# The value projection of an attention layer turned round: transposed with 512 moving columns, copied out, and transposed back by TensorE

### What is the reference?

```python
proj = x @ w_in[l] + b_in[l]
a, gt = proj[..., :c1], proj[..., c1:c2]
q, k, v = proj[..., c2:c3], proj[..., c3:c4], proj[..., c4:]
conv_out = conformer_conv(a, gt, w_dw[l], ln_conv_g[l], ln_conv_b[l])
attn_out = swa_gqa_sinks(q, k, v, sinks[l])
mix = jnp.concatenate([conv_out, attn_out], axis=-1) @ w_out[l] + b_out[l]
x = layer_norm(ALPHA * x + mix, ln_mix_g[l], ln_mix_b[l])
ffn = hier_moe(x, ...)            # 32 experts, two for each token
x = layer_norm(ALPHA * x + ffn, ln_ffn_g[l], ln_ffn_b[l])
```

### What was edited?

The v tile is projected like q and k: the 128 weight columns are held still and 512 tokens move past them, so that the result in `PR[1]` is v transposed. ScalarE copies it to SBUF, into `pT`, a tile that is free at that time. TensorE transposes it back in four pieces of 128 by 128, into another bank, `PR[2]`, and VectorE adds the bias from there. The transposes stand behind the first eighth of the output projection, ahead of the first scores; TensorE's wait for `v_ready` stands one piece later than it stood. To make room for the two new semaphores, the sixteen loads of the last stage share eight semaphores in place of sixteen, and the second eight of them each wait for a load of the first eight.

```diff
-        f_in = [sem(f"f_in{i}") for i in range(NT)]
+        f_in = [sem(f"f_in{i}") for i in range(NT // 2)]
...
             for t in range(NT):
-                sp.dma_start(fin[:, t, :], sum_t[t]).then_inc(f_in[t], 16)
+                if t >= NT // 2:
+                    sp.wait_ge(f_in[t - NT // 2], 16)
+                sp.dma_start(fin[:, t, :], sum_t[t]).then_inc(f_in[t % (NT // 2)], 16)
...
             def v_tile(c):
                 pe.wait_ge(S["qk_ready"], 5 * c + 2)
-                w = tile(c, NW - 1)
+                project(c, PR[1][:, :], NW - 1).then_inc(S["v_done"], 1)
+
+            def v_transposes(c):
+                pe.wait_ge(S["vT_ready"], c + 1)
                 for j in range(TT):
-                    cols_j = slice(j * P, (j + 1) * P)
-                    for k in range(KD):
-                        for i, (a, b_) in enumerate(((xTh, k), (xTh, KD + k), (xTl, k))):
-                            m = pe.matmul(PR[1][:, cols_j], a[:, k, cols_j], w[:, b_, :],
-                                          start=(k == 0 and i == 0), stop=(k == KD - 1 and i == 2))
-                m.then_inc(S["v_done"], 1)
+                    m = pe.transpose(PR[2][:, j * P:(j + 1) * P], pT[:, j, :], ident[:, :])
+                m.then_inc(S["vtr_done"], 1)
...
                 out_half(c - 1, 0)
+                v_transposes(c)
                 scores(c, 0)
...
                 x_transposes(c + 1, 0)
-                pe.wait_ge(S["v_ready"], c + 1)
                 out_half(c - 1, 1)
...
                 scores(c, 1)
+                pe.wait_ge(S["v_ready"], c + 1)
                 out_half(c - 1, 2)
...
+            def vT_evac(c):
+                act.wait_ge(S["v_done"], c + 1)
+                act.copy(pT[:, :, :], PR[1][:, :].rearrange("p (j n) -> p j n", j=TT)).then_inc(S["vT_ready"], 1)
...
             def v_evac(c):
-                dve.wait_ge(S["v_done"], c + 1)
-                if not (isinstance(c, int) and c == 0):
+                dve.wait_ge(S["vtr_done"], c + 1)
+                if c:
                     dve.wait_ge(S["halo_kv"], 2 * c)
-                src = PR[1][:, :].rearrange("p (j n) -> p j n", j=TT)
+                src = PR[2][:, :].rearrange("p (j n) -> p j n", j=TT)
```

More of the change, by code:

```diff
@@ L280, in build @@
             "var_done", "cv_sum", "cv_ready", "cpw_ready", "dg_ready", "bc_done", "crs_ready", "un_ready",
-            "mixc_ready", "q_done", "qk_ready", "v_done", "v_ready", "s_done", "sm_st", "sm_neg", "p_ready",
+            "mixc_ready", "q_done", "qk_ready", "v_done", "vT_ready", "vtr_done", "v_ready", "s_done", "sm_st", "sm_neg", "p_ready",
             "es_ready", "pn_ready", "ptr_done", "pT_ready", "pv_done", "o_ready", "halo_kv", "o_done",
@@ L993, in last_period @@
                 out_half(c - 1, 0)
+                v_transposes(c)
                 scores(c, 0)
+                out_half(c - 1, 1)
                 pe.wait_ge(S["v_ready"], c + 1)
-                out_half(c - 1, 1)
                 out_half(c - 1, 2)
@@ L1106, in _ @@
             v_tile(0)
+            v_transposes(0)
             first_period()
@@ L1360, in first_period @@
                 k_evac(1)
+                vT_evac(1)
             def middle_period(c):
@@ L1422, in middle_period @@
                 k_evac(c + 1)
+                vT_evac(c + 1)
             def last_period(c):
@@ L1499, in _ @@
             k_evac(0)
+            vT_evac(0)
             first_period()
@@ L1587, in total @@
             def total(t):
-                act.wait_ge(f_in[t], 16)
+                act.wait_ge(f_in[t % (NT // 2)], 16 * (t // (NT // 2) + 1))
                 act.activation(junk[:, t % 2, :], fin[:, t, :], ACT.Identity, accum_out=sums[:, t:t + 1]).then_inc(S["f_sum"], 1)
```

### What did one profiled run look like?

One profiled execution on the slowest core, in us unless ns is written; L12 is line 12 of the kernel. 1 busy time (PEld: TensorE's weight loads), 2 busy tenths in 40 slices (PEclk: granted clock), 3 DMA queues, 4 the chain that ended last, 5 costly groups with the idle time before them and its releaser, 6 DMA issues.

```text
span 1962.1 us, 23063 instructions
## 1 busy us (share of the span) xinstructions
PE 1659.6 (85%) x7569; PEld 1282.4 (65%) x7570; DVE 1329.7 (68%) x1780; ACT 798.5 (41%) x1374; POOL 351.0 (18%) x333
## 2 busy tenths in 40 slices
PE   1791599999999899689559999999999999999940
PEld 0681478457855675464347888888888887888830
DVE  3468969895969685723469845774574698574947
ACT  2312332423242231131037734663463577364735
POOL 2202202200211000000023221221222121222125
PEclk9995699998999799769779999999999999999975
DMA  6873224324431334021419976887685999678965
GB/s 194 262 246 129 82 94 157 120 86 149 151 129 65 126 143 150 33 76 54 171 53 334 343 219 187 291 308 232 183 290 174 353 369 380 207 259 288 360 202 231
DMA packets 145867, 386.46 MB, mean 197 GB/s; under 512 B 17486, under 2 KB 27887, under 8 KB 138638
## 3 DMA queue, kind: packets, MB, share of 16 engines
q1 hardware_dynamic: 131662, 334.31, 46.8%
q0 software_dynamic: 14144, 51.39, 10.9%
HBM read 312.27 MB, written 73.40 MB: 197 GB/s over the span
## 4 chain that ended last, share of the span: by engine, by line
PE 65%; DVE 16%; DMA 7%; issue 5%; POOL 3%; ACT 3%; SPq 1%; POOLq 0%; DVEq 0%; ACTq 0%
PE bank L725 12%; PE bank L1153 8%; DVE big L1684 8%; PE bank L1155 8%; PE bank L1154 8%; PE bank L796 6%; DMA arena<-in_w_dram 5%; PE bank L1170 4%; PE bank L1168 4%; PE bank L1169 4%; PE bank L1134 2%; PE bank L750 2%; PE bank L811 1%; PE bank L817 1%; POOL rs L580 1%
## 5 line engine op out<-in xcount | busy, mean ns | idle before, releaser
L1684 DVE SCALAR_TENSOR_TENSOR big<-big,cols 128x512 f32<-128x512 f32 x480 | 358.9, 803 | 3.2
L2119 DVE TENSOR_TENSOR rest<-arena,high 128x1024 fp32r<-128x1024 f32 x256 | 300.1, 1219 | 54.6 <-ACT high L1526 54.2
L1153 PE MATMUL bank<-high,xeh 128*128 128x512 f32 x768 | 305.4, 398 | 13.8 <-DVE xel L2111 13.8
L1155 PE MATMUL bank<-high,xel 128*128 128x512 f32 x768 | 300.6, 391 | 0.0
L1154 PE MATMUL bank<-rest,xeh 128*128 128x512 f32 x768 | 300.3, 391 | 0.0
L1526 ACT CAST high<-arena 128x1024 fp32r<-128x1024 f32 x256 | 253.5, 1053 | 81.0 <-DVE big L2098 38.4
L725 PE MATMUL bank<-xTh,ring 128*128 128x512 f32 x832 | 271.9, 402 | 5.1 <-DVE xTl L1629 5.1
L796 PE MATMUL bank<-arena,big 128*128 128x512 f32 x512 | 233.1, 610 | 1.6 <-ACT big L1301 1.6
L725 PEld LDWEIGHTS bank<-xTh,ring 128*128 128x128 f32 x832 | 160.8, 193 | 45.3 <-DVE xTl L1629 5.8
L1153 PEld LDWEIGHTS bank<-high,xeh 128*128 128x128 f32 x768 | 145.0, 189 | 44.8 <-issue 16.0
L796 PEld LDWEIGHTS bank<-arena,big 128*128 128x128 f32 x512 | 97.6, 195 | 117.1 <-issue 115.3
(11 more groups left out here) (206 smaller groups left out, 2347.8 us busy)
## 6 DMA issues: line engine op xcount, KB each, us to landing
arena<-in_w_dram SPq DMA_DIRECT2D x96, 2048.0 KB, 14.9
ring<-wi_d SPq DMA_DIRECT2D x42, 1024.0 KB, 4.8
wi_d<-ring SPq DMA_DIRECT2D x14, 1024.0 KB, 5.2
big<-in_x_dram SPq DMA_DIRECT2D x16, 512.0 KB, 4.9
res_d<-big SPq DMA_DIRECT2D x16, 512.0 KB, 3.0
arena<-res_d SPq DMA_DIRECT2D x16, 512.0 KB, 5.6
x_d<-arena SPq DMA_DIRECT2D x16, 512.0 KB, 2.7
sum_d<-arena SPq DMA_DIRECT2D x16, 512.0 KB, 3.6
```

What stands on the lines that cost most here:

```text
L1153: pe.matmul(dst[:, :], xeh[:, k, :], wh13[s][w][:, k, :], start=(k == 0), stop=False)
L1155: m = pe.matmul(dst[:, :], xel[:, k, :], wh13[s][w][:, k, :], start=False, stop=(k == KD - 1))
L1684: m = dve.scalar_tensor_tensor(mix[c % 2][:, ct, :], u[:, ct, k:k + T], w, mix[c % 2][:, ct, :], ALU.mult, ALU.add)
L2119: dve.tensor_tensor(wl[s][w][:, k2, :], we[s][w][:, k2, :], f32(wh13[s][w][:, k2, :]), ALU.subtract)\
```

### What were the times without the change?

| | |
|---|---|
| median of 3 runs | 1963.07 us (1962.17 to 1963.26) |
| profiled execution | 1963.83 us, span 1962.1 us |
| PE busy | 1659.6 us, 85% of the span |
| DVE busy | 1329.7 us, 68% |
| ACT busy | 798.5 us, 41% |
| POOL busy | 351.0 us, 18% |
| 147 to 340 us (first period) | PE busy 126.14 of 193, DVE 160.09, granted clock 0.78 |
| 340 to 545 us (second period) | PE busy 194.47 of 205, DVE 169.87, granted clock 0.93 |
| 545 to 746 us (third period) | PE busy 188.86 of 201, DVE 149.16, granted clock 0.94 |
| 1000 to 1900 us (experts) | PE busy 864.47 of 900, granted clock 0.99 |

### What was expected?

The prediction took TensorE to bound the kernel at chunks 2 and 3, with nothing gained at chunks 0 and 1; 3.9 + 4.3 = 8.2 us gave 1954.9 us, range 1950.5 to 1959.5 us.

### Did it help?

Change in run time: -0.47%.

The changed kernel took 1954.56 us (median of 5 runs, 1954.18 to 1955.67) against 1963.26 us (median of 5 runs, 1962.17 to 1965.69) for the kernel before on the same chip: a ratio of 0.9953, with a 95% interval of 0.9939 to 0.9968. It is 8.7 us faster.

The account below looks back on a forecast made before the run.

Parts of the forecast that it names:

- That chunk 0 gains nothing: End of chunk 0's projections: TensorE finishes its v tile long before VectorE finishes its taps, so the gain is 0.
- That ScalarE's copy hides: Between v tile and transposes: ScalarE's copy is hidden behind 6.92 us of output projection.
- That chunk 1 gains nothing: End of chunk 1's projections: VectorE's taps run to 347.5 us, 7 us beyond the v tile; TensorE waits, gain 0.
- The size at chunks 2 and 3: Behind the v tiles of chunks 2 and 3, where VectorE waits for TensorE: gains of 3.9 and 4.3 us.
- The term that was mis-sized: Each chunk's four transposes: 0.90 us, leaving 10.67 - 5.48 - 0.90 = 4.3 us of TensorE freed.
- VectorE's bias additions had been put too late: Chunk 2: three bias additions after the transposes end at about 549.7 us, where the first softmax starts, gaining 3.9 us.
- That the later stages start earlier by the sum: After chunk 3: later stages start earlier by the summed gains, 8.2 us; the last stage's shared semaphores cost nothing.
- The slower case: Second and third periods: granted clock falls 0.93 to 0.90, adding some 12 us, about 1967 us; chance of slower 0.03.

### Why was the prediction right, and where its terms were off?

It forecast 1954.9 us; the kernel took 1954.56 us.

**What made the kernel faster.** The v tile, 96 matmuls with 128 moving columns, held TensorE for 10.67 us; as 24 matmuls with 512 moving columns it takes about 5.4 us, and the four transposes back 0.44 us. That frees 4.8 us of TensorE for each chunk, and it reaches the end of the kernel at chunks 2 and 3 alone, where VectorE had done its convolution taps and stood idle for TensorE. With only those two turned round the kernel took 1953.74 us, a ratio of 0.9953 like the full change; with only chunks 0 and 1 turned round it took 1962.44 us, against 1963.57 us for the kernel before beside it. Chunk 3 alone gave 4.4 us and chunk 2 alone 4.3 us.

**That chunk 0 gains nothing** was argued from VectorE's taps, which end after TensorE's v tile. It held: with chunks 0 and 1 alone turned round the ratio was 1.0 (0.9988 to 1.0011). That kernel has the shared semaphores of the last stage as well, so they cost nothing either, to within about 2 us.

**That ScalarE's copy hides** behind the first eighth of the output projection held as well: at chunk 2 the copy ran for 0.58 us from 539.73 us, and the transposes began at 546.40 us without a wait.

**That chunk 1 gains nothing** was read from 17 us of taps without a gap, which end 7 us behind the v tile. It held: in the trace after, the statistics behind chunk 1 begin at 357.88 us (357.86 before), and TensorE, ahead by then, waits 4.78 us for VectorE. With 12 of those taps cut down to two columns in both kernels, the stretch around chunk 1 takes 30.1 us without the change and 25.3 us with it: the missing 4.8 us was there, behind VectorE. The 7 us were no measure of what VectorE held back, though. In the kernel before, TensorE's scores of chunk 1 ended at 349.3 us and VectorE's bias additions at 349.5 us, within 0.2 us of each other, and with the 12 taps cut down in the kernel before the stretch stayed at 30.1 us.

**The size at chunks 2 and 3** was given as 3.9 and 4.3 us and was 4.8 and 4.8 us. The term that was mis-sized is the transposes, counted at 0.90 us from four transposes in the chain at 468.19 us. That stretch ran at a granted clock of 0.50, the lower of TensorE's two levels (1.2 GHz); beside the v tile the clock is 1.00, the upper one, and four transposes take 0.44 us. The clock is the third figure from the right, first around the transposes that the size was taken from (before), then around those behind chunk 2's v tile (after):

```profile
465.00:470.00 5.00, 5.00 (x25) 5.00 (x26) 0.00 (x0) 0.77 (x2) 0.00 (x0) 0.50 0.00 0
```

```profile
546.00:547.00 1.00, 1.00 (x8) 0.71 (x7) 0.00 (x0) 0.00 (x0) 0.00 (x0) 1.00 1.08 455
```

That is the whole error at chunk 3. At chunk 2 it is half of it. VectorE's bias additions had been put too late by 0.7 us, the 0.46 us of the transposes among them: they end at 549.0 us, not at 549.7, and the first softmax begins at 549.06 us, 4.6 us sooner than before. The last 0.2 us come behind the softmax: the addition of the second eighth of the output projection waited for TensorE before (561.40 us) and begins 4.8 us sooner (556.59 us).

**That the later stages start earlier by the sum** did not hold step by step. In the profiled pair the lead fell from 4.8 to 2.6 us in the third period, where the clock was lower than before (0.81 against 1.00 at one projection tile, 6.62 us in place of 5.49). Chunk 3's v tile brought it to 7.4 us, and it rose to 9.4 us by the end of the last output projection and the router, where 32 matmuls of the output projection took 13.83 us in place of 15.52 at a clock of 1.00 in place of 0.89. The fall and the second rise nearly cancel: at the experts' first weight split the lead was 9.4 us, of 9.6 us for two gains of 4.8. The experts' stage then took 956.7 us in place of 956.0, which leaves 8.7 us; in six profiled kernels, with and without the change, that stage lay between 954.0 and 958.6 us, and why is open.

**That the time came within 0.4 us of the forecast** is in part luck. The gain was sized 1.4 us too low (8.2 for 9.6), and 0.9 us of clock and experts' stage that stood at zero in the sum went the other way. Nor can the medians tell the two sums apart: the interval of the ratio, 0.9939 to 0.9968, is a gain of 6.3 to 12.0 us. What the traces show beyond it are the 4.8 us at each of two places.

**The slower case**, a lower clock over the whole of the second and third periods that would cost some 12 us, did not come. The mean granted clock fell from 0.917 to 0.912, and in single stretches it moved both ways.

**What a matmul with few moving columns costs.** Here 128 columns took 10.67 / 96 = 111 ns and 512 columns 5.49 / 24 = 229 ns, both at a granted clock of 1.00. The Trainium skill, in "TensorE: Matmul & The Clock Gate", section "LDWEIGHTS (loading the stationary operand)", puts the load of a weight tile, in ns, at its columns divided by 1.2, which for 128 columns is an estimate of 107 ns. The trace is near that only as the pace of a stream in which each matmul has its own load, and only at this clock: one load of the v tile is recorded as 192 ns, so that the recorded loads overlap, and at a clock of 0.50 four transposes, each with a load of its own, took 0.90 / 4 = 225 ns each. No run here varied the load by itself, so that the load sets the 111 ns is not shown. The section "Back-to-back issue gap" of the same page gives about 81 ns for 128 moving columns in a sustained stream, and there the measured 111 ns decides.

### What carries over to other kernels?

Ask for each copy of a repeated stage who is waited for behind it, not for the stage as such: of four equal v tiles two were worth 4.8 us each and two nothing, though TensorE was busy 85% of the span. Take a duration from a row at the clock of the place where the work will stand; the row from a half-clock stretch doubled it here (0.90 us for 0.44). A matmul that moves 128 columns with a weight load of its own cost nearly half of one that moves 512 (111 against 229 ns), so four narrow ones replaced by one wide one, and a few transposes at the end, paid here wherever TensorE was waited for.

### What did the runs show of the hardware that was not expected?

A change of a few microseconds upstream went with other places of the stretches of lower clock further down. The last 32 matmuls of the output projection, untouched by the change and some 180 us behind it, took 15.52 us in the kernel before, with chunks 0 and 1 alone turned round, and in the kernel before with taps cut; they took 13.83 us in the five profiled kernels with chunk 2 or 3 turned round. Each kernel was profiled once here, and what decides where such a stretch falls is open. The shifts seen were about 1 to 2 us each, at most about a third of what one chunk's v tile is worth. The experts' stage, some 250 us behind the change, varied by more: 954.0 to 958.6 us in six profiled kernels, with and without the change, with TensorE busy for 859.9 to 861.0 us in each. A gain of this size is read better at its own place in the trace, where it was 4.8 us every time, than at the end of the kernel.
